# A two-layer decoder step: the last feed-forward product moved to VectorE, single waits for differences, earlier activations in the embedding, one mixer unit moved up

### Which function is being tuned?

```python
def swiglu(h, w_gu, w_down):
    gate, up = jnp.split(h @ w_gu, 2, axis=-1)
    return (jax.nn.silu(gate) * up) @ w_down
...
for li in range(2):                       # D_MODEL 1024, D_FF 2816, 512 + 32 tokens
    h = h + 0.5 * swiglu(rms_norm(h, ffn1_norm[li]), ffn1_w_gu[li], ffn1_w_down[li])
    u = rms_norm(h, mix_norm[li])
    m, s = (gla_mixer if li == 0 else hgrn2_mixer)(u, ...)   # gated linear recurrence, 4 or 8 heads
    h = h + m
    h = h + 0.5 * swiglu(rms_norm(h, ffn2_norm[li]), ffn2_w_gu[li], ffn2_w_down[li])
    gate = jax.nn.sigmoid(rms_norm(h, ple_norm[li]) @ ple_w_gate[li])
    h = h + gate * (p[li] @ ple_w_proj[li])
return rms_norm(h, final_norm), new_states
```

### What does the change do?

- In each of the four feed-forward networks the last product of gate and up (tile 21) is formed by VectorE, between the low parts of tiles 11 and 12, and no longer by GpSimd.
- The four low parts of the differences are made in the order T2, T3, T1, T4, two of them only after the second gate is evicted, and TensorE waits for each by itself.
- In the embedding of layer 0, ScalarE and VectorE make the next network's activations (UH, UL) tile by tile while TensorE runs the last gate unit, each as soon as the unit has read that tile; a new semaphore counts those reads.
- In the first group of each mixer TensorE runs the first feature unit of the second group ahead of the matmuls for the variances. VectorE's, ScalarE's and GpSimd's work there keeps its order.

The list of semaphore names, with the new u_free, is left out here.

```diff
...
-        def products(slot, nk, k0, kt_total, bank, xh, xl, m0=0, kw=P, before=None, w0=0, cut=HALF):
+        def products(slot, nk, k0, kt_total, bank, xh, xl, m0=0, kw=P, before=None, w0=0, cut=HALF, read=None):
...
                                        start=(kk == 0 and part == 0), stop=(kk == kt_total - 1 and part == 2))
+                if read is not None and k < nk - 1:
+                    mm.then_inc(read, 1)
             return mm
...
                 if k == 0:
-                    pe.wait_ge(s["diff_lo"], 4 * F + 4)
+                    pe.wait_ge(s["diff_lo"], 4 * F + 1)
                 pe.wait_ge(s["sum_lo"], nth(F, 5, k, 2))
...
                 pe.wait_ge(s["sum_lo"], nth(F, 5, k, 3))
+                if k == 0:
+                    pe.wait_ge(s["diff_lo"], 4 * F + 2)
                 product(2, *diff(T3), b + 3, True)
                 pe.wait_ge(s["part_copied"], nth(F, 3, k, 2))
+                if k == 0:
+                    pe.wait_ge(s["diff_lo"], 4 * F + 3)
                 product(3, *diff(T1), b + 1, False)
+                if k == 0:
+                    pe.wait_ge(s["diff_lo"], 4 * F + 4)
                 pe.wait_ge(s["sum_lo"], nth(F, 5, k, 4))
...
             for j in range(gr.nfeat):
-                feature_tile(gr, j, n)
+                if gr.g == 0 or j:
+                    feature_tile(gr, j, n)
                 n += 1
...
             inter(3)
+
+            if gr.g == 0:
+                feature_tile(GROUPS[gi + 1], 0, GROUPS[gi + 1].start)
...
                         pe.wait_ge(s["ple_t"], 8 * l + m - 3)
-                    products((n + i) % RING, KT_D, 0, KT_D, 2 * (m % 4), UH, UL, before=wait_u(e) if m == 0 else None)\
-                        .then_inc(s["mm_units"], 1)
+                    products((n + i) % RING, KT_D, 0, KT_D, 2 * (m % 4), UH, UL, before=wait_u(e) if m == 0 else None,
+                             read=s["u_free"] if l == 0 and m == KT_D - 1 else None).then_inc(s["mm_units"], 1)
                 if m == 0:
...
             norm(e)
-            for i, (t, sign) in enumerate(((T1, -1.0), (T2, -1.0), (T3, 1.0), (T4, -1.0))):
-                act.wait_ge(s["diff_u"], 16 * F + 4 * i + 4)
+            for t, sign, made in ((T2, -1.0, 8), (T3, 1.0, 12), (T1, -1.0, 12), (T4, -1.0, 16)):
+                act.wait_ge(s["diff_u"], 16 * F + made)
                 act.activation(TD[:, t, 0, :], TDF[:, t, 1, :], ACT.Copy, scale=sign).then_inc(s["diff_hi"], 1)
...
                 if m == KT_D - 1 and l == 0:
-
-                    act.wait_ge(s["mm_units"], n + len(PLE_ORDER))
-                    high_out(e + 1, 0)
+                    for k in range(KT_D - 1):
+                        act.wait_ge(s["u_free"], k + 1)
+                        high_out(e + 1, k)
                 act.wait_ge(s["ple_t"], 8 * l + m + 1)
...
             if l == 0:
-                for m in range(1, 4):
-                    high_out(e + 1, m)
+                act.wait_ge(s["mm_units"], n + len(PLE_ORDER))
+                act.wait_ge(s["h_done"], 8 * (e + 1) + KT_D)
+                high_out(e + 1, KT_D - 1)
             square_out(e + 1, KT_D - 1)
-            if l == 0:
-                for m in range(4, KT_D):
-                    high_out(e + 1, m)
-            else:
+            if l == 1:
                 scaled_out(KT_D - 1)
...
-            def diffs_low():
+            def diffs_low(i0, i1):
                 dve.wait_ge(s["diff_u"], 16 * F + 16)
-                for i, (t, sign) in enumerate(((T1, -1.0), (T2, -1.0), (T3, 1.0), (T4, -1.0))):
+                for i, (t, sign) in tuple(enumerate(((T2, -1.0), (T3, 1.0), (T1, -1.0), (T4, -1.0))))[i0:i1]:
                     dve.wait_ge(s["diff_hi"], 4 * F + i + 1)
...
+            def last_hidden():
+
+                dve.wait_ge(s["prod_out"], nth(F, 4, NK - 1, 4))
+                dve.wait_ge(s["silu_done"], NF * (F + 1))
+                dve.wait_ge(s["hid_mul"], NF * (F + 1) - 1)
+                dve.tensor_tensor(HID[:, NF - 1, :], tG[:, :], tU[:, :], ALU.mult).then_inc(s["hid_mul"], 1)
+
             def hid_low(f):
...
             gate_out(0)
-            diffs_low()
+            diffs_low(0, 2)
             sums(0)
...
             gate_out(1)
+            diffs_low(2, 4)
             for k in range(NK):
...
                 hid_low(f)
+                if f == 11:
+                    last_hidden()
                 if f == 16:
...
                         residual(m - 1)
+                    if m == KT_D - 1:
+                        for k in range(KT_D - 2):
+                            tile_low(e + 1, k)
                     dve.wait_ge(s["mm_units"], n + i + 1)
...
                     dve.tensor_copy(halves(PX[:, j, :]), pair(2 * ((j + 2) % 4))).then_inc(s["p_out"], 1)
-            tile_low(e + 1, 0)
+            tile_low(e + 1, KT_D - 2)
             residual(KT_D - 1)
-            for m in range(1, KT_D):
-                tile_low(e + 1, m)
+            tile_low(e + 1, KT_D - 1)
...
         def ffn(F):
-            for f in range(NF):
+            for f in range(NF - 1):
                 if f < PLAIN:
...
```

More of the change, by code:

```diff
@@ L263, in _build @@
         "sq_mm sq_out ks_made seqmask_made os_out o_out osq_made var_mm var_ln ors_made og_pre og_silu og_made og_made_p out_hi out_lo ple_t ple_sig "
-        "p_turned p_feat p_hi p_lo p_out ple_mm ple_x y_even y_made y_turned ssq_turned y_out_a y_out_v"
+        "p_turned p_feat p_hi p_lo p_out ple_mm ple_x u_free y_even y_made y_turned ssq_turned y_out_a y_out_v"
     ).split()
```

### What does the profiler show before the change?

How to read it: one execution, slowest core, us unless ns; L and a number is a source line. 1 busy time by engine, 2 the same in 40 slices (tenths; PEclk the granted TensorE clock), 3 DMA queues, 4 the chain that set the end, 5 groups by cost and what they waited for, 6 DMA issues and landing times.

```text
span 2310.7 us, 41754 instructions
## 1 busy us (share of the span) xinstructions
PE 2243.5 (97%) x17519; PEld 2187.3 (95%) x17519; DVE 1572.7 (68%) x2132; ACT 1087.2 (47%) x1567; POOL 426.2 (18%) x283
## 2 busy tenths in 40 slices
PE   7999999999999999999999999999998999999998
PEld 6999999989899999999999999998888899999998
DVE  7888833546568888535788883358577678886344
ACT  5555622343445555423555562364464555555234
POOL 5222201111121221201222220102011112222001
PEclk9999999999999999999999999999999999999999
DMA  3333332224243333333233333321332333333331
GB/s 113 110 95 107 94 101 82 82 74 121 67 115 92 92 110 99 92 94 92 65 101 107 95 104 91 89 74 46 93 104 72 93 89 92 110 92 101 101 91 50
DMA packets 385752, 213.33 MB, mean 92 GB/s; under 512 B 6959, under 2 KB 379342, under 8 KB 385566
## 3 DMA queue, kind: packets, MB, share of 16 engines
q1 hardware_dynamic: 385344, 210.59, 32.2%
q10 hardware_dynamic: 190, 0.05, 0.0%
q0 software_dynamic: 32, 0.03, 0.0%
HBM read 198.98 MB, written 11.67 MB: 91 GB/s over the span
## 4 chain that ended last, share of the span: by engine, by line
PE 85%; DVE 6%; ACT 4%; issue 2%; POOL 2%; DMA 0%; SPq 0%; ACTq 0%; DVEq 0%; POOLq 0%
PE ps L544 38%; PE ps L597 35%; PE ps L730 5%; POOL hidden L2128 1%; DVE hid_low L1659 1%; DVE w_low L1533 1%; PE ps L767 1%; ACT w_high L1061 1%; PE ps L886 1%; PE ps L823 1%; DVE ex L1846 1%; PE ps L808 1%; PE ps L901 0%; DVE u_low L1546 0%; DVE gate_sum L1854 0%
## 5 line engine op out<-in xcount | busy, mean ns | idle before, releaser
L597 PE MATMUL ps<-u_diffs,w_high 128*128 128x272 f32 x2560 | 487.4, 288 | 2.7 <-ACT ps L1160 2.7
L597 PEld LDWEIGHTS ps<-u_diffs,w_high 128*128 128x128 f32 x2560 | 401.5, 188 | 3.5 <-issue 3.5
L2128 POOL TENSOR_TENSOR hidden<-t_gate,t_up 128x544 f32<-128x544 f32 x88 | 229.7, 2610 | 762.9 <-ACT t_gate L1183 762.9
L597 PE MATMUL ps<-u_diffs,w_low 128*128 128x272 f32 x1280 | 368.9, 288 | 0.0
L1533 DVE TENSOR_TENSOR w_low<-w_raw,w_high 128x1024 fp32r<-128x1024 f32 x205 | 268.5, 1325 | 109.2 <-ACT w_high L1061 108.7
L544 PE MATMUL ps<-hid_high,w_high 128*128 128x272 f32 x1408 | 291.3, 288 | 3.8 <-DVE w_low L1533 2.1
L544 PE MATMUL ps<-hid_high,w_low 128*128 128x272 f32 x1408 | 289.5, 288 | 0.0
L544 PE MATMUL ps<-hid_low,w_high 128*128 128x272 f32 x1408 | 289.2, 287 | 0.0
L597 PE MATMUL ps<-u_high,w_low 128*128 128x272 f32 x960 | 278.2, 290 | 0.0
L597 PE MATMUL ps<-u_low,w_high 128*128 128x272 f32 x960 | 276.0, 288 | 0.0
L597 PE MATMUL ps<-u_high,w_high 128*128 128x272 f32 x960 | 274.9, 286 | 0.7 <-DVE w_low L1629 0.7
(11 more groups left out here) (262 smaller groups left out, 4179.6 us busy)
## 6 DMA issues: line engine op xcount, KB each, us to landing
w_raw<-in_ffn_w_gu_dram SPq DMA_DIRECT2D x176, 512.0 KB, 5.1
w_raw<-in_ffn_w_down_dram SPq DMA_DIRECT2D x64, 512.0 KB, 4.4
w_raw<-in_hgrn_w_in_dram SPq DMA_DIRECT2D x32, 512.0 KB, 4.1
w_raw<-in_gla_w_in_dram SPq DMA_DIRECT2D x25, 512.0 KB, 4.1
w_raw<-in_ffn_w_down_dram SPq DMA_DIRECT2D x32, 384.0 KB, 4.4
w_raw<-in_ple_w_gate_dram SPq DMA_DIRECT2D x16, 512.0 KB, 4.8
states_s<-in_state_gla_dram SPq DMA_DIRECT2D x8, 512.0 KB, 4.6
out_gla_s_dram<-states_s SPq DMA_DIRECT2D x8, 512.0 KB, 3.5
```

The lines of the kernel that those rows point to most:

```text
L597: mm = pe.matmul(ps[:, bank, 0:HALF], half_slot(w, base, h)[:, k * P:(k + 1) * P], x(k), start=start and k == 0 and part == 0, stop=k == K ...
L2128: pool.tensor_tensor(HID[:, f, :], tG[:, :], tU[:, :], ALU.mult).then_inc(s["hid_mul"], 1)
```

### How long did it take before?

| | |
|---|---|
| median of 3 runs | 2317.91 us (2316.95 to 2319.27) |
| profiled execution: its own time, its span | 2312.48 us, 2310.7 us |
| TensorE matmuls busy | 2243.5 us (97%) |
| VectorE busy | 1572.7 us (68%) |
| ScalarE busy | 1087.2 us (47%) |
| GpSimd busy | 426.2 us (18%) |
| mean granted TensorE clock | 0.996 of full speed |

### Did it help?

About level: a run takes 0.38% more time than it did.

| | before | after |
|---|---|---|
| median | 2316.4 us (6 runs, 2313.05 to 2319.27) | 2325.1 us (6 runs, 2322.06 to 2327.25) |
| ratio | | 1.0038, 95% interval 1.0027 to 1.0048 |
| profiled execution: its own time, its span | 2312.48 us, 2310.7 us | 2325.46 us, 2323.7 us |
| mean granted clock in it | 0.996 | 0.992 |

The change makes the kernel 8.7 us slower; 4.9 us faster was forecast. The two spans differ by 13.0 us, more than the medians, because the profiled execution of before was one of its quickest (its clock was 0.996, and 22 other executions of the same kernel average 0.993), so the medians are the measure of the change.

The account below looks back on a forecast made before the run. TensorE was taken to bound the kernel, gaining only where it waits for other engines. Terms of -5.8, -3.5, +3.7 and +1.2, and -0.5 us summed to -4.9 us, so 2313 us, range 2308 to 2319 us.

Parts of the forecast that it names:

- feature unit moved up: First group of each mixer: variances gain about 1.2 us, state products meet the logarithm; +3.7 us layer 1, +1.2 us layer 0.
- split differences: Feed-forward networks, low parts of the differences: TensorE hardly waits for them; -0.5 us.
- earlier activations in the embedding: Embedding of layer 0, after the last gate unit: 4.1 us idle on TensorE, about 0.6 us kept; -3.5 us.
- last product on VectorE: Start of each down projection: VectorE replaces GpSimd's 8.53 us product and ends 1.5 us earlier, four times; -5.8 us.
- a case to which it gave little chance: Feed-forward networks: late differences hold the third weight sum 1.3 us each, hidden product gives nothing; 2324 us; slower 0.12.

### Why was the prediction wrong?

**The main cause of the slowdown is the feature unit that was moved ahead of the variances.** Alone it makes the kernel 9.1 us slower (2326.0 against 2316.94 us), and with it alone put back the changed kernel takes 2315.91 us, like before. The unit used to run behind the variances and cover the logarithm and the chain that follows: scale of each head, a product on GpSimd (layer 1) or a copy on VectorE (layer 0), eviction (copying out) of that unit, state updates. Moved ahead it covers nothing of that; TensorE waits 1.3 and 2.4 us in layer 0 and 2.1 and 2.6 us in layer 1, 8.4 us. In exchange the variances cost TensorE less: in layer 0 a wait of 1.0 us ahead of them is gone and they take 4.26 us for 4.48, in layer 1 a wait of 0.4 us is gone and they take 4.26 us for 4.48 as well. That leaves 2.5 us in layer 0 and 4.1 us in layer 1, 6.6 us.

The forecast was a sum of four terms. Against each part timed alone (us, minus is faster):

| part | forecast | measured alone, interval |
|---|---|---|
| feature unit moved up | +4.9 | +9.1 (7 to 13) |
| split differences | -0.5 | +5.7 (3.5 to 7.4) |
| earlier activations in the embedding | -3.5 | +1.8 (-0.7 to 3.7), so none shown |
| last product on VectorE | -5.8 | -7.2 (-9 to -4) |
| sum | -4.9 | +9.4; the whole change +8.7 |

The largest cost is the moved unit; the largest error of the forecast is the differences, by 6.2 us, then the embedding and the moved unit. Three of the four terms failed.

**For the moved unit the mechanism was right and the size was not.** The forecast said that the state products would now meet the logarithm and the state updates, and took 1.2 us for layer 0 and 3.7 us for layer 1, 4.9 us in all; the waits come to 2.5 and 4.1 us, and measured were 9.1 us in all, by the interval 7 to 13. Three things were missed.

- Layer 0 was scaled from layer 1 by the length of its logarithm. But in layer 0 VectorE has a copy of 1.98 us in that chain which layer 1 lacks, and its two products with the head scale take 2.54 us there, against 1.36 us in layer 1. The kernel before has the same two rows, so they could have been read ahead. This is VectorE's timeline of the changed kernel in layer 0, from the scale products (L1996) over the copy (L1776) to the states (L2004):

```profile
527.57 2.54 DVE L1996 TENSOR_TENSOR out_gate<-out_gate,head_rstd 128x544 f32<-128x544 f32 x2 [10.18 <-ACT head_rstd L1443]
530.03 1.98 DVE L1776 COPY gate_sum<-out_gate 128x1024 f32<-128x1024 f32 x1
...
533.99 2.43 DVE L2004 SCALAR_TENSOR_TENSOR states_s<-states_s,decay_seq,ps 128x256 f32<-128x256 f32 x6
```

- In layer 1 the forecast took 1.2 us off for waits inside the variances, which took 5.64 us. Those were not waits but mostly half clock: the kernel before had a granted clock of 0.83 from 1640 to 1650 us, where they lie (busy us of each engine, then, third from the right, the clock),

```profile
1640.00:1650.00 10.00, 10.00 (x52) 7.40 (x52) 3.07 (x5) 5.56 (x9) 0.00 (x0) 0.83 0.01 2
```

and in the changed kernel with the moved unit put back the same variances take 4.48 us, behind a wait of 0.38 us, in its timeline:

```profile
1645.58 4.48 PE L894 MATMUL ps<-k,ones 128*128 128x512 f32 x16 [0.38 <-ACT k L1419]
```

With the unit ahead of them they take 4.26 us in the changed kernel's chain of waits, so 0.6 us are gained with the wait, and not 1.2:

```profile
1657.16 4.26 PE ps L898 x16
```

- A wait of TensorE was priced at its own length. After the 2.4 us wait in layer 0 the granted clock was at 1.2 GHz (half clock), and the unit behind it took 8.19 us in place of the 6.18 us of before. With the new waits filled by spare products the same unit takes 6.19 us, as the chains of waits of the two kernels show (changed kernel first):

```profile
536.47 2.08 PE ps L913 x12
538.56 8.19 PE ps L544 x48
```

```profile
537.12 1.14 PE ps L912 x12
538.25 6.19 PE ps L544 x48
```

With the state products ahead of it (2.08 against 1.14 us) that is 2.9 us of half clock in this one execution. The filled kernel is still 7.1 us slower than before (2323.29 against 2316.17 us), near the 6.6 us of the waits. How the 9.1 us divide stays open: by the medians the clock's share is the other 2 us, with intervals that overlap, while by the mean clock 5.4 us of half clock went away with the filling (22.8 us before it, 17.4 us after). The Trainium skill ("TensorE: Matmul & The Clock Gate", What's actually happening) says that the clock depends on how busy TensorE has been lately; the trace agrees, with 0.57 behind the wait and 1.00 where it was filled.

**The split differences were taken for nothing and cost 5.7 us.** The forecast said that TensorE hardly waits for them, and put -0.5 us down; that was true of before. It then named, within a case to which it gave little chance, the damage that did come: VectorE makes two differences, 2.48 us, after the second gate and ahead of the low parts of the weight sums, and so starts the first of the 20 product rounds late. With this part alone a network's stretch of gate and up is 1.4 to 1.9 us longer, and there are four networks. That the unlikely case also named 2324 us, close to the measured 2325.1 us, is luck: that case left out the gain of the product on VectorE, which came in full, and the moved unit's higher cost and the missing gain in the embedding made up for it. The step that failed is to judge a move by who waits for the moved work; what counts is the work that now stands behind it on the same engine.

**The embedding was to gain 3.5 us and gains nothing** (2317.97 against 2316.17 us alone, interval -0.03% to +0.16%). The forecast counted 3.5 of TensorE's 4.1 us without matmuls behind the last gate unit as gained. The step that failed is the assumption that the high parts could start as that unit frees its first tiles. On ScalarE they stand behind the square of the sixth residual, which with this part alone ends at 1119.3 us, when the last unit, begun at 1113.6 us, is within 0.3 us of its end. VectorE's six low parts then run before that unit's eviction, which starts 5.1 us after the unit's end, where it started at once before. So the first wait is as long as before, 1.9 us, and TensorE's waits there fall by only 0.7 us, from 3.6 us before (first line) to 2.9 us with this part alone:

```profile
PE ps L544 <- DVE u_low L1546: 3.6, 3, 1.9
...
PE ps L544 <- DVE u_low L1546: 2.7, 2, 1.9
PE ps L561 <- POOL ssq L2117: 0.2, 1, 0.2
```

No gain shows in the time; whether something behind takes the 0.7 us back is not shown, as it lies at the end of the interval.

**The product on VectorE was right in mechanism and size.** Forecast were 1.5 us for each network, 5.8 us in all; alone it gains 7.2 us, interval 0.18% to 0.40%, or 4 to 9 us. GpSimd's product took 8.52 us beside VectorE's low parts, where the product of the tile before it, with VectorE idle, took 1.37 us; these are GpSimd's two rows in the timeline of the kernel before, and the last row of VectorE's run of low parts:

```profile
256.85 1.37 POOL L2128 TENSOR_TENSOR hidden<-t_gate,t_up 128x544 f32<-128x544 f32 x1 [8.13 <-ACT t_gate L1183]
270.64 8.52 POOL L2128 TENSOR_TENSOR hidden<-t_gate,t_up 128x544 f32<-128x544 f32 x1 [12.41 <-ACT t_gate L1183]
275.29 2.65 DVE L1659 TENSOR_TENSOR hid_low<-hidden,hid_high 128x544 fp32r<-128x544 f32 x4
```

GpSimd's product ends at 279.16 us, 1.2 us after VectorE's run, which ends at 277.94 us; it is 1.2 us in the other three networks too. So it looks as if the product waited until VectorE paused and then took about its usual time, while VectorE's low parts kept their 0.65 us each.

The Trainium skill ("SBUF — State Buffer", SBUF: two separate sides) says that VectorE with two SBUF inputs and GpSimd reading SBUF lock one pair of ports against each other: whichever starts first has it for its whole instruction, and the other waits. The trace agrees with such a lock, by these times, and adds that a run of VectorE's instructions kept GpSimd out to its end; that the wait for the ports is what stretches the 8.52 us was not tried by itself.

The parts alone add up: 9.1 + 5.7 + 1.8 - 7.2 = 9.4 us, against 8.7 us for the change, so no effect of the parts on each other shows beyond the intervals.

### What carries over to other kernels?

Before a piece of TensorE's work is moved up, look at what runs on the other engines behind its old place: a unit that seems to stand in the way may be the cover of a long chain, and that chain is counted for each layer by its own rows, not scaled from another's. A piece of work moved on VectorE is priced by what it now delays on VectorE, even where nobody waits for the piece itself. A change of several parts is best timed part by part: here one part worth 7 us was hidden under two that cost 9 and 6.

### What did the runs show of the hardware?

- One GpSimd product of 128x544 took 1.37 us with VectorE idle and 8.52 us with VectorE running low parts back to back, and then ended 1.2 us after VectorE's run did, in each of the four networks.
- A wait of 2.4 us on TensorE was followed by a stretch at 1.2 GHz (0.57 of the clock over 8 us). Not every wait was: in layer 1 of the changed kernel the unit behind the 2.6 us wait took 6.18 us, the usual time. How much half clock an execution has differs too: the mean clock of the kernel before went from 0.991 to 0.996. A row can therefore hold half clock that looks like waiting, as the 5.64 us of the variances did; the granted clock of the stretch tells the two apart.
